# A two-layer hybrid decoder trunk on 8 cores: input squares and the first join moved, key tiles counted apart, the first two output chunks interleaved with the last heads

**Profiler page.** One profiled execution on the slowest core, in us unless ns is written; L12 is line 12 of the kernel. 1 busy time (PEld: TensorE's weight loads), 2 busy tenths in 40 slices (PEclk: granted clock), 3 DMA queues, 4 the chain that ended last, 5 costly groups with the idle time before them and its releaser, 6 DMA issues.

```text
span 627.1 us, 9005 instructions; the slowest of 8 cores (617.6 to 627.1 us)
## 1 busy us (share of the span) xinstructions
PE 588.4 (94%) x3402; PEld 453.2 (72%) x3402; DVE 334.2 (53%) x652; ACT 318.1 (51%) x617; POOL 151.7 (24%) x175
## 2 busy tenths in 40 slices
PE   6999899959999998999999999998999999999996
PEld 4788898949899876888888888998983333443631
DVE  3666664738787846554645746555540052654211
ACT  4566975756877745654655645555550112333100
POOL 0580310001000182460650832234331021110000
PEclk9999899969999999999999999999999999999999
DMA  8997879937776521101302126699999999999996
GB/s 218 308 293 227 238 198 267 287 113 199 216 200 204 168 77 59 67 1 68 99 3 78 56 59 177 173 284 327 311 303 325 332 311 313 333 334 315 332 329 206
DMA packets 38091, 131.85 MB, mean 210 GB/s; under 512 B 4256, under 2 KB 4768, under 8 KB 38048
## 3 DMA queue, kind: packets, MB, share of 16 engines
q1 hardware_dynamic: 36176, 124.88, 64.3%
q10 hardware_dynamic: 1872, 6.40, 3.7%
HBM read 130.74 MB, written 0.52 MB: 209 GB/s over the span
## 4 chain that ended last, share of the span: by engine, by line
PE 69%; DMA 13%; ACT 7%; DVE 6%; issue 2%; POOL 1%; SPq 0%; ACTq 0%; DVEq 0%
PE bank L1741 14%; PE bank L2112 10%; PE bank L1762 7%; PE bank L1764 7%; PE bank L1763 7%; PE bank L1745 6%; PE bank L2097 4%; DMA sq_raw<-in_xs 3%; DMA raw_c<-in_wob 3%; DMA raw_a<-in_wo 3%; DMA raw_a<-in_qup 2%; PE bank L2101 2%; DMA xk_raw<-in_xk 2%; PE bank L2009 2%; PE bank L1968 1%
## 5 line engine op out<-in xcount | busy, mean ns | idle before, releaser
L1162 DVE TENSOR_TENSOR low_a<-raw_a,high_a 128x1024 fp32r<-128x1024 f32 (+2 forms) x111 | 129.8, 1185 | 85.1 <-ACT high_a L736 83.1
L736 ACT ACTIVATE high_a<-raw_a 128x1024 fp32r<-128x1024 f32 (+2 forms) x117 | 114.4, 996 | 54.8 <-DMA raw_a<-in_wo 24.6
L1741 PE MATMUL bank<-xq,high_a 128*128 128x384 f32 x320 | 97.2, 370 | 3.3 <-DVE cq_raw L1197 2.4
L1745 PE MATMUL bank<-xq,low_a 128*128 128x192 f32 x320 | 78.6, 256 | 0.0
L1741 PE MATMUL bank<-qn,high_a 128*128 128x384 f32 x256 | 74.2, 361 | 3.1 <-POOL low_a L647 3.1
L1741 PEld LDWEIGHTS bank<-xq,high_a 128*128 128x128 f32 x320 | 61.6, 194 | 5.7 <-DVE cq_raw L1197 2.5
L1745 PE MATMUL bank<-qn,low_a 128*128 128x192 f32 x256 | 62.1, 252 | 1.0 <-DVE qn L1162 1.0
L1745 PEld LDWEIGHTS bank<-xq,low_a 128*128 128x128 f32 x320 | 62.6, 196 | 0.0
L1762 PE MATMUL bank<-high_a,c_hi 128*128 128x512 f32 x128 | 51.0, 398 | 1.1 <-DVE kr_l L1162 1.0
L1764 PE MATMUL bank<-high_a,c_lo 128*128 128x512 f32 x128 | 50.0, 391 | 0.0
L1741 PEld LDWEIGHTS bank<-qn,high_a 128*128 128x128 f32 x256 | 47.4, 188 | 3.6 <-issue 3.6
(11 more groups left out here) (298 smaller groups left out, 1162.9 us busy)
## 6 DMA issues: line engine op xcount, KB each, us to landing
raw_a<-in_gate SPq DMA_DIRECT2D x32, 512.0 KB, 4.9
raw_a<-in_wo SPq DMA_DIRECT2D x32, 512.0 KB, 6.7
raw_c<-in_bin SPq DMA_DIRECT2D x31, 512.0 KB, 9.0
raw_b<-in_bin SPq DMA_DIRECT2D x30, 512.0 KB, 9.3
raw_c<-in_wob SPq DMA_DIRECT2D x22, 512.0 KB, 15.1
raw_a<-in_qup SPq DMA_DIRECT2D x12, 512.0 KB, 5.2
raw_b<-in_kvw SPq DMA_DIRECT2D x10, 512.0 KB, 8.2
raw_b<-in_wob SPq DMA_DIRECT2D x10, 512.0 KB, 18.0
```

Of the source, the lines that this page charges most:

```text
L736: return nc.scalar.activation(dst, src, ACT.Copy)
L1162: return nc.vector.tensor_tensor(dst, src, high.bitcast(F32), ALU.subtract)
L1741: return nc.tensor.matmul(dst[:, 0:2 * WIN].rearrange("p (a w) -> p a w", a=2), w_hi[:, cols], both, start=first, stop=last)
L1745: return nc.tensor.matmul(dst[:, 0:WIN], w_lo[:, cols], highs, start=False, stop=False)
```

**Starting point.**

| What | Value |
|---|---|
| median of 3 runs | 627.32 us (625.64 to 630.1) |
| profiled execution, time | 628.95 us |
| its span, slowest core (core 4) | 627.1 us |
| spans of the other cores | 617.6 to 626.0 us |
| mean granted clock, all cores | 0.986 to 0.992 |
| busy in the span | PE 94%, PEld 72%, DVE 53%, ACT 51%, POOL 24% |

**Reference program.**

```python
D_MODEL, SEQ, MLA_HEADS, MLA_NOPE, MLA_ROPE, MLA_V = 2048, 512, 16, 128, 64, 128

def mla_mixer(h, cos, sin, w_in, g_qa, w_q_up, g_kva, w_kv_up, g_qn, g_kn, w_o):
    proj = h @ w_in                      # h is rms_norm(x), so it needs the mean square of x
    c_q, c_kv, k_rope, gate = jnp.split(proj, [...], axis=-1)      # 512, 512, 64, 2048 wide
    q = (rms_norm(c_q, g_qa) @ w_q_up).reshape(B, S, MLA_HEADS, MLA_QK)
    kv = (rms_norm(c_kv, g_kva) @ w_kv_up).reshape(B, S, MLA_HEADS, MLA_NOPE + MLA_V)
    k_nope, v = jnp.split(kv, [MLA_NOPE], axis=-1)
    k = jnp.concatenate([k_nope, jnp.broadcast_to(k_rope[:, :, None, :], ...)], axis=-1)
    q, k = rms_norm(q, g_qn), rms_norm(k, g_kn)      # then rotary on the last 64 of each
    o = dense_causal_attention(q, k, v).reshape(B, S, MLA_WIDTH)
    return (o * jax.nn.silu(gate)) @ w_o

x = x + mla_mixer(rms_norm(x, a_norm), ...)                  # layer 0
k_band, v_band = shared_kv(x, kv_norm, kv_w, ...)            # rms_norm(x) @ kv_w, banded
x = x + swa_mixer(rms_norm(x, b_norm), k_band, v_band, ...)  # layer 1: w_in 2048 x 4096, w_o 2048 x 2048
```

**Change tried.**

- Squares: pairs are squared after gate chunks 0, 3, 6 and 9 and not after 0, 2, 4 and 5. The mean over keys that needs them moves from gate chunk 6 to 10, and the tanh at gate chunk 9 waits for them, as its tile shares their buffers.
- First join: the copy and the join of the first query-latent chunk come ahead of the rotary copies, of the squares of pair 1 and of the split of one weight unit, on ScalarE and VectorE.
- Key tiles: the transposes of keys and of rotary keys signal apart, so the high and low parts of the keys start after four transposes; the scores' first three products wait for the key parts alone.
- Output chunks 0 and 1: first halves (heads 0 to 7) of both, then heads 8 to 13 of both, then heads 14 and 15 of both. The steps of heads 14 and 15 are called at tiles 9, 12 and 22 of these 32 (counted from 0). Units 1 and 2 of wo change places in memory.
- The three loads into raw_once are issued after wo units 8, 9 and 10 and not after 14, 20 and 26. They still wait for the last head's product.

```diff
 SQUARED_AT_KEY = {14: 2}
-SQUARED_AT_CQ = {}
-SQUARED_AT_GATE = {0: 6, 2: 8, 4: 10, 5: 12}
+SQUARED_AT_GATE = {0: 6, 3: 8, 6: 10, 9: 12}
 XK_AFTER = {0: 0, 1: 1, 2: 2, 4: 3, 5: 4, 6: 5, 8: 6, 10: 7, 12: 8}
 EARLY_AFTER = (12, 15, 18, 21, 24, 27)
-ONCE_AFTER = (14, 20, 26)
+ONCE_AFTER = (8, 9, 10)
 ONCE_AT, ONCE = 50, len(ONCE_AFTER)
...
+        def wo_unit(j, half):
+            return j + 2 * half if j < 2 else 2 * j + half
+
         def out_count(n):
...
             if n < N_BIN:
-                return used(unit("wo", 2 * (n - N_WO) + 1))
+                return used(unit("wo", wo_unit(n - N_WO, 1)))
             if n < N_WOB:
...
                 if h >= 2:
-                    pool.wait_ge(s_ktr, h - 1)
+                    pool.wait_ge(s_ktr, 2 * (h - 1))
                 if part < 2:
...
             latents_high(3)
-            rotary_halves()
-            input_squares(4)
...
                     act.wait_ge(s_gate, 1)
+                else:
+                    act.wait_ge(s_xsq, len(SQUARES))
                 nc.scalar.activation(th[:, :, :], gate[:, 8 * b:8 * b + 8, :], ACT.Tanh, scale=0.5).then_inc(s_th, 1)
...
             for j in range(KL):
-                splits(end_cq(j))
+                if j:
+                    splits(end_cq(j))
                 second_half(N_CQ + j)
...
                 else:
+                    rotary_halves()
+                    splits(end_cq(j))
+                    input_squares(4)
                     rotary_squares()
-                input_squares(SQUARED_AT_CQ.get(j, 0))
                 if j == 1:
...
             def keys_high(h):
-                act.wait_ge(s_ktr, h + 1)
+                act.wait_ge(s_ktr, 2 * h + 1)
                 if h >= 2:
                     act.wait_ge(s_sc, 2 * h - 2)
-                copy(k_hi[:, h % 2, :], bank[1][:, :])
+                copy(k_hi[:, h % 2, :], bank[1][:, :]).then_inc(s_kh, 1)
+                act.wait_ge(s_ktr, 2 * h + 2)
                 copy(kr_h[:, h % 2, :], bank[0][:, :]).then_inc(s_kh, 1)
...
                 latents_low(j)
-            rotary_joined()
...
             for j in range(KL):
-                splits(end_cq(j))
+                if j:
+                    splits(end_cq(j))
                 if j == 3:
...
                     latent_queries_low(j - 1)
+                else:
+                    rotary_joined()
+                    splits(end_cq(j))
                 if j == 1:
...
                     nc.vector.tensor_copy(r_q[:, :], bank[2][:, 0:WIN]).then_inc(s_rq, 1)
-                if j == 6:
+                if j == 10:
                     key_means()
...
             def keys_low(h):
-                dve.wait_ge(s_kh, h + 1)
-                rest(k_lo[:, h % 2, :], bank[1][:, :], k_hi[:, h % 2, :])
+                dve.wait_ge(s_kh, 2 * h + 1)
+                rest(k_lo[:, h % 2, :], bank[1][:, :], k_hi[:, h % 2, :]).then_inc(s_kd, 1)
+                dve.wait_ge(s_kh, 2 * h + 2)
                 rest(kr_l[:, h % 2, :], bank[0][:, :], kr_h[:, h % 2, :]).then_inc(s_kd, 1)
...
                     elif t == 1:
-                        pe.wait_ge(s_kd, A_GRP * g)
+                        pe.wait_ge(s_kd, 2 * A_GRP * g)
                     elif t == 0 and g:
...
                         if t == 1:
-                            pe.wait_ge(s_kd, A_GRP * g + 3)
+                            pe.wait_ge(s_kd, 2 * (A_GRP * g + 3))
                     else:
...
                 if h:
-                    pe.wait_ge(s_kd, h)
+                    pe.wait_ge(s_kd, 2 * h - 1)
                 if h % A_GRP == 3:
...
                 for t in range(TT):
-                    nc.tensor.transpose(bank[1][:, t * P:(t + 1) * P], k_tok[:, t, at:at + NOPE], ident)
+                    mm = nc.tensor.transpose(bank[1][:, t * P:(t + 1) * P], k_tok[:, t, at:at + NOPE], ident)
+                mm.then_inc(s_ktr, 1)
                 pe.wait_ge(s_krs, h + 1)
+                if h:
+                    pe.wait_ge(s_kd, 2 * h)
                 for t in range(TT):
...
             def scores(h):
-                pe.wait_ge(s_kd, h + 1)
+                pe.wait_ge(s_kd, 2 * h + 1)
                 for t in range(2):
...
                     three(dst, qn[:, h, a], qn[:, h, b], k_hi[:, h % 2, 0:n], k_lo[:, h % 2, 0:n], True, False)
+                    if t == 0:
+                        pe.wait_ge(s_kd, 2 * h + 2)
                     nc.tensor.matmul(dst, qr[:, h, a], kr_h[:, h % 2, 0:n], start=False, stop=False)
...
-            def last_heads(k):
-
-                if k == 9:
-                    outputs(A_HEADS - 2)
-                if k == 12:
-                    transposed_probs(A_HEADS - 1)
-                if k == A_HEADS - 2:
-                    outputs(A_HEADS - 1)
-                pe.wait_ge(s_ogl, k + 1)
-
-            window_chunk(N_WO, rows_of("wo", 0), halves(qn), last_heads)
+            def output_tile(j, k, first, last):
+
+                both, highs = halves(qn)(k)
+                w_hi, w_lo = weights(unit("wo", wo_unit(j, k // 8)))
+                dst, cols = out_bank(N_WO + j), slice(k % 8 * P, (k % 8 + 1) * P)
+                if last:
+                    nc.tensor.matmul(dst[:, 0:WIN], w_lo[:, cols], highs, start=False, stop=False)
+                both_out = dst[:, 0:2 * WIN].rearrange("p (a w) -> p a w", a=2)
+                mm = nc.tensor.matmul(both_out, w_hi[:, cols], both, start=first, stop=last)
+                if not last:
+                    mm = nc.tensor.matmul(dst[:, 0:WIN], w_lo[:, cols], highs, start=False, stop=False)
+                return mm
+
+            def first_outputs():
+
+                for j in range(2):
+                    bank_free(N_WO + j)
+                    for k in range(8):
+                        if j and k == 1:
+                            outputs(A_HEADS - 2)
+                        if j and k == 4:
+                            transposed_probs(A_HEADS - 1)
+                        if j == 0:
+                            pe.wait_ge(s_ogl, k + 1)
+                        mm = output_tile(j, k, k == 0, False)
+                    mm.then_inc(s_used, 1)
+                for j in range(2):
+                    for k in range(8, A_HEADS - 2):
+                        if j and k == 8:
+                            outputs(A_HEADS - 1)
+                        if j == 0:
+                            pe.wait_ge(s_ogl, k + 1)
+                        output_tile(j, k, False, False)
+                for j in range(2):
+                    for k in range(A_HEADS - 2, A_HEADS):
+                        pe.wait_ge(s_ogl, k + 1)
+                        mm = output_tile(j, k, False, k == A_HEADS - 1)
+                    mm.then_inc(s_used, 1)
+
+            first_outputs()
...
-            for j in range(1, KD):
+            for j in range(2, KD):
                 n = N_WO + j
...
+def first_pair(units):
+
+    return np.ascontiguousarray(units[[0, 2, 1, 3] + list(range(4, len(units)))])
+
+
 def standing_pairs(w):
...
         "vup": moving(kv_up[:, :, NOPE:].reshape(LORA, -1)),
-        "wo": standing(arr(a_w_o)[0]), "kvw": moving(arr(kv_w)), "bin": moving(arr(b_w_in)[0]),
+        "wo": first_pair(standing(arr(a_w_o)[0])), "kvw": moving(arr(kv_w)), "bin": moving(arr(b_w_in)[0]),
         "wob": moving(arr(b_w_o)[0]),
```

**Estimate beforehand.** TensorE was taken to set the pace up to the output chunks, the full DMA queue (some 325 GB/s) from about 412 us; 10 + 1.5 + 2.5 + 1 + 2 = 17 us off 627.3 gave about 610 us, range 603 to 619.

**Outcome.** The kernel now needs 1.2% less time.

The kernel takes 620.43 us after the change (median of 4 runs, 619.09 to 621.68), against 628.71 us for the kernel before in the same comparison (median of 4 runs): ratio 0.988, 95% interval 0.984 to 0.992. The gain is 1.2%, some 8 us, where 17 us were forecast, and the time lies above the range of 603 to 619 us. In some executions of these kernels one die shows a lower granted clock and the time is 640 us or more; the times and ratios given here are of the other executions.

A forecast was written before the change was run, and what follows sets the result against it.

The forecast's parts named there:

- the squares: Query chunks at 125 to 133 us: pairs three gate chunks apart have time to land, saving about 7.5 + 2.5 = 10 us.
- the first join: First query-latent chunk: moving it ahead ends a 2.4 us TensorE wait; later weight splits leave 1.5 us, clock included.
- the keys counted apart: Key tiles: waits for kr_l of 2.6 + 2.6 us shrink through copies no longer ahead of scores and shared transposes: 2.5 us.
- the last heads: First output chunks: the new order of tiles hides about 1 us of waiting and does no less work.
- the earlier loads: Three raw_once loads, 1.5 MB, fill a queue at 236 GB/s over 16 us: at most 4.4 us, taken as 2 us.
- the clock's 2.5 us: At 130 to 140 us, behind the 7.8 us wait: low clock costs about 2.7 us, of which 2.5 were counted as regained.
- the way to the other side: Deferred squares hold the gates elsewhere, early loads delay wo units by 4.7 us, the DMA stream keeps the end: 630 us.

**Why the prediction was wrong: right in direction, and the squares gave under 3 us where 10 were forecast.**

The forecast was 610 us, 17 us less than before: 10 us from the squares, 1.5 from the first join, 2.5 from the keys counted apart, 1 from the last heads, 2 from the earlier loads. The kernel gained 8.3 us in time (620.43 against 628.71 us), and 7.2 us in the mean span of its cores.

**The main cause of the gain** is the first join together with the keys: their two stages gave 5.2 of the 7.2 us. With the join moved alone the kernel took 621.41 us against 624.97 (ratio 0.994). The query latents' stage fell from 43.8 to 41.3 us. Before, TensorE waited 2.4 us or more for the join on every core, and the clock fell behind it on all 8. After, it waited 1.2 to 1.5 us at that place for the next weight split, as the forecast had expected, and the clock fell on none. The slowest core of each trace in 72 to 77 us, core 4 before and core 2 after the change (window, length, busy us of TensorE, its weight loads, VectorE, ScalarE and GpSimd, granted clock, DMA share, GB/s):

```profile
72.00:77.00 5.00, 3.16 (x12) 3.16 (x13) 4.52 (x8) 4.98 (x9) 0.00 (x0) 0.66 0.95 260
```

```profile
72.00:77.00 5.00, 3.76 (x27) 3.54 (x26) 3.49 (x9) 4.97 (x10) 0.00 (x0) 1.00 0.87 222
```

So half of the wait went, and all of the low clock. The forecast had 1.5 us, clock included, and was too low by 1 us. The second part is the keys. The stretch from the last query chunk to the first output chunk fell by 2.7 us, from 175.9 to 173.2 us, where 2.5 were forecast; it was 2.6 to 2.7 us shorter in every kernel with the keys counted apart and unchanged in every one without; the keys' change was not run alone. The waits for kr_l (5.2 us) went, and 2.1 us of waiting for GpSimd's scaled rotary keys came to light in their place.

**The step that failed is the first term: that deferring the pairs of squares gives back the 7.8 us wait and the clock's 2.5 us, 10 us in all.** The wait itself went, as forecast; it was 7.8 us on the slowest core and 6.4 us in the mean of the 8. But the stage from the first to the last query-chunk matmul fell only from 101.9 to 99.1 us. Summed over 100 to 212 us, as the mean of 8 cores, TensorE idled 8.75 us before and 5.87 us after, and the low clock cost 2.90 us before and 2.99 us after (busy time times one less the granted clock, in steps of 2 us). So of the 10 us, 2.9 came from waits and none from the clock. Another trace of the same code as before idled 7.45 us in these 112 us, so even the 2.9 us are uncertain by a good 1 us. The forecast priced what goes at the old places and nothing at the new ones. It named the squares holding the gates at other places as the way to the other side, but together with late output weights, as a case that loses the whole gain (630 us), where it gave 0.06 to a time within 1%. What stood at the new places:

- ScalarE still does the 2.1 us of work for each pair, in program order ahead of weight copies and of the queries' own squares. At gate chunk 9 the last pair now stands straight ahead of the tanh and its table load: 2.1 + 1.28 + 1.49 us in a row, and TensorE waits 2.4 us for the q_sq behind them. The Trainium skill, in "ScalarE: Activation LUTs", section "What ACT_TABLE_LOAD costs", gives about 1283 ns for the load; the 1.28 us here agree. With the three last pairs taken over 64 columns and their loads whole, this wait was 0.8 us on every core and the stage took 96.1 us.
- The pairs' loads were not harmless either. One pair is 1 MB in the queue that the weights come through, and it is asked for as soon as the pair before is squared. The forecast had the queue with room for the weights again. The opposite happened: ScalarE's waits for the pairs in 100 to 210 us fell from 4.3 us to nothing, and its waits for gate weights rose from 0.4 to 3.0 us (means of 8 cores). With three pairs' loads left out and the work whole, these were 1.7 us, and the stage took 94.6 us.
- The two together would make up what was missing: 99.1 - 3.0 - 4.5 = 91.6 us, where the forecast had in effect 101.9 - 10 = 92. That is an estimate: the kernel without both wasn't run, and it adds differences of single traces, taken on different chips. That a stage of 92 us can be had is shown: with the pairs over 64 columns, the two cores on which the clock never fell took 91.9 and 92.1 us. They had the loads whole, so the loads' 4.5 us is no price that every core pays.
- The clock gave nothing back because short waits brought it down as well. Before, it fell on every core at a wait of 4.8 to 7.8 us; after the change it fell on every core at one of 1.6 to 2.2 us, and on four of the 8 again at the 2.4 us wait. The first of these on core 2:

```profile
139.00:140.00 1.00, 0.47 (x5) 0.38 (x4) 1.00 (x2) 1.00 (x3) 0.00 (x0) 1.00 0.97 389
140.00:141.00 1.00, 0.00 (x0) 0.00 (x0) 1.00 (x3) 1.00 (x5) 0.00 (x0) 0.70 1.05 414
141.00:142.00 1.00, 0.94 (x9) 0.35 (x9) 1.00 (x2) 0.23 (x2) 0.00 (x0) 0.50 1.00 410
...
146.00:147.00 1.00, 1.00 (x5) 1.00 (x5) 0.81 (x1) 0.00 (x0) 0.00 (x0) 0.50 0.00 0
```

These are stretches of 1 us of core 2 after the change: length, busy us of TensorE, its weight loads, VectorE, ScalarE and GpSimd, the granted clock, the DMA share and GB/s. The clock is at 0.50 from 141 to 147 us, that is 1.2 GHz, with TensorE busy nearly throughout.

**The last heads (1 us) and the earlier loads (2 us) gave nothing.** With this part alone the kernel took 625.57 us against 624.97 (ratio 1.000, 0.998 to 1.003), and the stage of the output chunks took the same 83.8 us. After the whole change it took 84.3 us. Two steps failed here. The wait for the last head's low part (1.0 us) did go, but chunks 0 and 1 now end together, so chunk 2 waits until VectorE has read the bank of chunk 0, up to 2.4 us on one core. The read itself is short (0.36 us); VectorE stood before it at the split of a weight unit that was late. Core 2 after the change (start, us, instruction, idle before and what ended it):

```profile
405.18 1.06 ACT L738 ACTIVATE high_a<-raw_a 128x1024 fp32r<-128x1024 f32 x1 [4.25 <-DMA raw_a<-in_wo]
406.27 1.23 DVE L1168 TENSOR_TENSOR low_a<-raw_a,high_a 128x1024 fp32r<-128x1024 f32 x1 [4.08 <-ACT high_a L738]
407.80 0.36 DVE L1514 TENSOR_TENSOR x<-bank,x 128x192 f32<-128x192 f32 x1
408.21 0.45 PE L1751 MATMUL bank<-qn,high_a 128*128 128x384 f32 x1 [2.41 <-DVE x L1514]
```

Whether the three early loads made that unit late stays open, as the new order and the early loads were not run apart. And filling the queue bought nothing at the end, though it was fuller (294 GB/s for 236 at 396 to 412 us). The forecast took layer 1 for bound by the queue, since the DMA share is 0.99 there. It isn't: from its first matmul to the last of the bin units it took 121.9 us in the mean in both kernels, with TensorE busy for 132.5 of the 133 us from 467 to 600 us on the slowest core of each. So it was before the change on core 4, with a DMA share of 0.99 (columns as above):

```profile
467.00:600.00 133.00, 132.47 (x717) 55.28 (x717) 43.10 (x94) 29.76 (x71) 11.60 (x10) 1.00 0.99 323
```

Here the full queue showed only that loads are asked for as soon as there is room. That the whole gain of the earlier stages reached the end came from TensorE's pace, not from the queue's; that step of the forecast came out for another reason than it gave.

**The squares' share of the outcome** is small. Put back alone, they left the kernel at a ratio of 0.990 (0.987 to 0.993) where the whole change has 0.988, and their stage 1.6 us longer, by single traces, and two traces of the same code differed by 1.4 us there. Moved alone they gave 0.999 (0.996 to 1.001), and 1.1 us in the mean span of the cores over all executions. Which of these waits would close first if the pairs moved elsewhere wasn't tried.

The chance of 0.92 for faster by over 1% was borne out by the median, though the ratio's interval reaches up to 0.992; the range was too tight on the upper side, as it held no case in which the largest term lost more than half of itself.

**What to carry to other kernels.**

When work on an in-order engine is moved to take away a wait, price it at its new place as well: its own time, what then stands behind it (here a tanh with its table load), and its load in the queue. And when a wait has a fall of the clock behind it, don't count the clock's part as gained before every wait left in the stretch has been looked at: here it was gained whole where 1.2 us of a wait of 2.4 us were left, and not at all where waits of 1.6 us took the place of one of 7.8. Before counting on a fuller queue, see whether the engine that eats from it is already busy all the time.

**What the runs showed of the hardware.**

What a fall of the clock costs did not follow the length of the wait ahead of it. Over the gate stage the low clock cost 2.9 us with a longest wait of 7.8 us (before) and 3.0 us with a longest one of 2.4 us (after). Nor did the length say whether it fell: on core 2, with the last pairs over 64 columns, it fell after a wait of 1.0 us, the only one over 0.8 us in that stage; on core 6 before the change it stayed at 1.00 after one of 1.9 us. And the same wait did not always bring a fall: at the 2.4 us wait for q_sq behind the tanh, after the change, core 2 stayed at 1.00 and core 0 fell to 0.50 once TensorE was busy again. Stretches of 1 us, columns as above, core 2 and then core 0:

```profile
164.00:165.00 1.00, 0.00 (x0) 0.00 (x0) 1.00 (x1) 1.00 (x3) 0.00 (x0) 1.00 0.66 184
...
166.00:167.00 1.00, 1.00 (x14) 0.87 (x7) 0.98 (x1) 0.00 (x0) 1.00 (x2) 1.00 0.70 287
```

```profile
160.00:161.00 1.00, 0.00 (x0) 0.00 (x0) 1.00 (x3) 1.00 (x4) 0.00 (x0) 1.00 0.94 225
...
162.00:163.00 1.00, 1.00 (x7) 1.00 (x8) 1.00 (x1) 0.00 (x0) 1.00 (x2) 0.86 0.21 86
163.00:164.00 1.00, 1.00 (x5) 1.00 (x5) 1.00 (x2) 0.00 (x0) 1.00 (x1) 0.50 0.00 0
```

What decides between the two stays open here. In stretches of 1 us the clock is at 1.00 or 0.50, and between them only where it changes. The Trainium skill, "TensorE: Matmul & The Clock Gate", section "Part 1: The HAM clock gate", has the ratio that the activity monitor sets as binary, half or full rate; these stretches agree.
